# A table cast in the background of a diffusion trunk: its 96 pieces issued in two stretches instead of one

**Profile.** The page is one execution under the profiler, slowest core; times in us unless marked ns, Lnnn a source line. Parts: engine busy times, 40 slices in busy tenths (PEclk is TensorE's granted clock), DMA queues, the critical chain, the costliest instruction groups (busy, mean ns, idle before and its releaser), DMA issues.

```text
span 3045.5 us, 44768 instructions; the slowest of 8 cores (3022.5 to 3045.5 us)
## 1 busy us (share of the span) xinstructions
PE 2597.7 (85%) x13305; PEld 1236.7 (41%) x13305; DVE 1911.3 (63%) x5550; ACT 979.9 (32%) x1602; POOL 249.5 (8%) x357
## 2 busy tenths in 40 slices
PE   6777772764456899998899999999999999999997
PEld 2322241422224344444434445544444554444443
DVE  0153220698987578987458899847789983433334
ACT  2335432354535112433211144421124442211111
POOL 0222130211210000000000000000000000000000
PEclk8998776986568999999999999999999999999998
DMA  8989999698833977899977567876656787766662
GB/s 234 152 130 183 160 151 184 119 112 125 145 111 161 248 214 208 236 246 242 226 212 215 165 203 235 263 226 213 198 170 211 242 256 228 234 193 189 201 187 90
DMA packets 247642, 587.53 MB, mean 193 GB/s; under 512 B 14896, under 2 KB 148688, under 8 KB 217840
## 3 DMA queue, kind: packets, MB, share of 16 engines
q1 hardware_dynamic: 207840, 415.47, 46.7%
q0 software_dynamic: 39568, 169.20, 29.4%
HBM read 560.30 MB, written 158.37 MB: 236 GB/s over the span
## 4 chain that ended last, share of the span: by engine, by line
PE 63%; DMA 14%; DVE 13%; issue 6%; ACT 2%; SPq 1%; POOL 0%; another core or an unknown queue 0%; DVEq 0%; ACTq 0%; POOLq 0%
PE pp_psX L1519 24%; PE pp_psY L1530 24%; PE pp_psW L1508 3%; PE pp_psS L1486 2%; DMA sb_wk<-wk_scr 2%; PE pp_psX L772 2%; DMA sb_U<-u_scr 2%; PE pp_psW L523 2%; DMA sb_U<-peer_ut 2%; DMA sb_wqT<-w_qT 2%; PE pp_psX L756 1%; DMA x_scr<-sb_xo 1%; DVE sb_hotB L1723 1%; DMA sb_wr<-w_in 1%; PE pp_psX L801 1%
## 5 line engine op out<-in xcount | busy, mean ns | idle before, releaser
L1519 PE MATMUL pp_psX<-sb_h2T,sb_U 128*128 128x512 bf16 x4096 | 975.9, 381 | 52.9 <-DMA sb_U<-u_scr 49.8
L1530 PE MATMUL pp_psY<-sb_V,sb_P 128*128 128x512 bf16 x4096 | 967.7, 379 | 10.8 <-DVE sb_acc L1748 9.8
L1573 ACT ACTIVATE sb_gl<-pp_psX 128x512 bf16<-128x512 f32 x512 | 305.0, 597 | 1183.9 <-PE pp_psX L1519 1168.8
L1519 PEld LDWEIGHTS pp_psX<-sb_h2T,sb_U 128*128 128x128 bf16 x4096 | 393.1, 98 | 499.6 <-issue 67.6
L1530 PEld LDWEIGHTS pp_psY<-sb_V,sb_P 128*128 128x128 bf16 x4096 | 392.3, 98 | 453.8 <-issue 20.6
L1735 DVE TENSOR_TENSOR sb_P<-sb_gl,sb_Wc 128x512 bf16<-128x512 bf16 x512 | 216.2, 422 | 474.1 <-ACT sb_gl L1573 306.6
L1748 DVE TENSOR_TENSOR sb_acc<-pp_psY,sb_acc 128x512 f32<-128x512 f32 x480 | 329.5, 686 | 155.4 <-PE pp_psY L1530 152.5
L1565 ACT ACTIVATE sb_Wst<-pp_psW 128x512 bf16<-128x512 f32 x512 | 300.5, 596 | 312.7 <-PE pp_psW L1508 295.0
L1508 PE MATMUL pp_psW<-sb_hotA,sb_hotB 128*128 128x128 bf16 x2048 | 209.8, 229 | 21.5 <-DVE sb_hotB L1726 12.7
L1508 PEld LDWEIGHTS pp_psW<-sb_hotA,sb_hotB 128*128 128x128 bf16 x2048 | 160.9, 102 | 136.3 <-issue 46.1
L1723 DVE TENSOR_TENSOR sb_hotB<-sb_iota,sb_ijgT 128x1024 bf16<-128x1024 bf16 x256 | 184.1, 719 | 23.7 <-PE pp_psW L1508 23.4
(11 more groups left out here) (181 smaller groups left out, 2177.6 us busy)
## 6 DMA issues: line engine op xcount, KB each, us to landing
sb_U<-u_scr SPq DMA_DIRECT2D x240, 512.0 KB, 6.3
sb_V<-v_scr SPq DMA_DIRECT2D x120, 1024.0 KB, 6.8
gate_scr<-sb_Wst POOLq DMA_DIRECT2D x64, 1024.0 KB, 9.5
sb_Wc<-gate_scr SPq DMA_DIRECT2D x64, 1024.0 KB, 12.0
sb_wm<-w_mod SPq DMA_DIRECT2D x24, 1024.0 KB, 12.9
u_scr<-peer_ut POOLq DMA_DIRECT2D x48, 512.0 KB, 31.0
v_scr<-peer_vt POOLq DMA_DIRECT2D x48, 512.0 KB, 33.0
sb_wk<-wk_scr SPq DMA_DIRECT2D x16, 1024.0 KB, 12.2
```

Source lines behind the costliest of these rows:

```text
L1519: mm = pe.matmul(psX[n % 2][:], lhsT=U[n // 2 % NU][:, n % 2, kc, :], rhs=h2T[g % 2][:, kc, :], start=(kc == 0), stop=(kc == KC - 1))
L1530: mm = pe.matmul(psY[n % 2], lhsT=P[ch % 2][:, b, k * 128:(k + 1) * 128], rhs=V[(2 * ch + half) % 3][:, b, :], start=(b == 0), stop=(b == ...
L1573: S.then_inc(act.activation(out=gl[n % 3][:], in_=psX[n % 2][:], func=AF.Gelu_apprx_tanh), "gelu", n)
```

**Old kernel.**

| | before |
|---|---|
| time, median of 3 runs | 3034.39 us (3027.2 to 3310.66) |
| profiled execution | 3046.49 us |
| its span, slowest core (core 2) | 3045.5 us |
| spans of the 8 cores | 3022.5 to 3045.5 us |
| PE busy | 2597.7 us, 85% |
| DVE busy | 1911.3 us, 63% |
| ACT busy | 979.9 us, 32% |
| GpSimd's DMA queue (q0) | 169.20 MB, 29.4% of 16 engines' span |
| SyncE's DMA queue (q1) | 415.47 MB, 46.7% of 16 engines' span |
| chain that ended last | PE 63%, DMA 14%, DVE 13%, issue 6% |

**Computes.**

```python
def trunk_layer(x, mods, lw, attend, h0_f, h0_b):
    ...
    h = modulated_norm(x, g_mix, sh1, sc1)
    q, k, v, xr, yg = mixer_inputs(h, w_in, conv_w, conv_b)
    o_att = attend(q, k, v, attn_sink)
    o_rnn, hf, hb = rglru_mixer(xr, yg, rg_w_a, rg_b_a, rg_w_i, rg_b_i, rg_lambda, h0_f, h0_b)
    mix = jnp.concatenate([o_att, o_rnn.astype(o_att.dtype)], axis=-1)
    x = x + ga1 * jnp.einsum('bsm,md->bsd', mix, w_out)
    h2 = modulated_norm(x, g_ffn, sh2, sc2)
    x = x + ga2 * peer(h2, pq, psk, pu, pv)
    return x, k, v, hf, hb

# peer, for each block of 128 tokens: top-k routing over product keys, then
        u = jnp.take(u_tab, eid, axis=0)
        act = jax.nn.gelu(jnp.einsum('td,thkd->thk', xb, u).astype(jnp.float32))
        vv = jnp.take(v_tab, eid, axis=0)
        return jnp.einsum('thk,thkd->td', (g * act).astype(vv.dtype), vv)
```

**Change tried.** The 96 pieces, their order, their sizes and what waits for them stay as they are; the planned times at which they are issued change. Before, they were spaced evenly from 51.0 to 627.7 of the plan. Now the first 36 are spaced evenly from 51.0 to 281.3 (20 ahead of the latent output projection), none is issued from there to 379.3, and the other 60 are spaced from 379.3 to 704.2.

```diff
@@ pool_conv
             pieces = []
             for c in range(NCH):
                 pieces += [(0, p, c // 4) for p in range(4 * c, 4 * c + 4) if not CAST_U(p)]
                 pieces += [(1 + h, i, c // 4) for i in (2 * c, 2 * c + 1) if not CAST_V(i) for h in range(2)]
-            t0, t1 = PT[(0, "N", 1)], PT[(1, "out", 0)]
+            first = len(pieces) * 3 // 8
+            t0, t1 = PT[(0, "N", 1)], PT[(0, "out", 0)] - 20
+            t2, t3 = PT[(1, "N", 1)], PT[(1, "N2", 1)]
             for n, (tab, i, q) in enumerate(pieces):
-                yield t0 + (t1 - t0) * n / len(pieces)
+                yield t0 + (t1 - t0) * n / first if n < first else t2 + (t3 - t2) * (n - first) / (len(pieces) - first)
                 src, dst, r, col = (pu_d, u16_d, i // 2, i % 2) if tab == 0 else (pv_d, v16_d, i, tab - 1)
                 cols = slice(col * 2048, (col + 1) * 2048)
                 S.then_inc(pool.dma_start(out=dst[r, :, cols], in_=src[r * 128:(r + 1) * 128, cols]), f"tab{q}", by=16)
```

**Effect.** Change in run time: -1.1%.

| | before | after |
|---|---|---|
| time, median | 3034.39 us of 3 runs; 3045.81 with one more, taken beside the changed kernel | 3006.93 us (3004.03 to 3009.02, 4 runs) |
| ratio to before | | 0.9891, 95% interval 0.9866 to 0.9916 |
| profiled execution, spans of the 8 cores | 3022.5 to 3045.5 us | 2972.4 to 3006.4 us |
| PE busy, slowest core | 2597.7 us | 2595.0 us |
| DVE busy, slowest core | 1911.3 us | 1909.7 us |

The change takes 1.1% off, 33 us of about 3040 (3040 x 0.0109; by the interval 26 to 41 us). Bytes and TensorE's busy time are the same to 0.1%, so the time came out of waits.

A forecast was written before the change was run, and what follows sets the result against it. The prediction took transfers to set the pace at the latent unit's end, with the DMA engines busy throughout. It took 35 - 5 - 5 = 25 us off 3034 us, giving 3009 us, range 2980 to 3040 us.

The forecast's parts named there:

- The chain waits 44 us for a store and 45 us for a load: End of the latent unit: the chain waits 44.11 us for a token store, then 45.38 us for the key products' load.
- Nine pieces are issued in the stretch, and about two more are in flight; before that point little moves (36 pieces where 38 stood): Latent unit's end: nine cast pieces issued there, the last at 475.9 us, about two in flight; all move behind the context unit's norm.
- 38 us for eleven pieces, and more if a cast costs more; 35 us of it shorten the chain: Latent unit's end: eleven 512 KB pieces, 5.8 MB at 154 GB/s, take 38 us; 35 us come off the chain's 89 us.
- the mean byte: Pricing of the moved pieces: a cast costs what the queue's average byte does, at 154 GB/s; it may cost more.
- 5 us for slower weight loads beside the context unit: Beside the context unit pieces stand 11% denser; slower weight loads give back 5 us, VectorE being busy there, not the queue.
- 5 us for the last stores and first table loads: Before the expert stage: its last awaited stores and first table loads share the queue with the last pieces, costing 5 us.
- Slower, if the context unit's end lost as the latent unit's did: 3044 us: Context unit's end: last pieces hold up stores the expert stage awaits; 45 us lost against 35 us gained gives 3044 us.

**Why the prediction was right, and where its terms were off.**

The time was forecast at 3009 us with a range of 2980 to 3040 us, within 2%, as a gain of 25 us; measured were 3006.93 us and a gain of 33 us (ratio 0.9891, 0.9866 to 0.9916). The direction and the main mechanism held; three of the terms were mis-sized, and in part against each other, so that the time came out as close as this is partly luck.

**The main cause.** With no piece of the cast issued just ahead of and beside the latent output projection, one wait of TensorE went away. Its first routing matmul, which stands in its list within the context unit's first norm half, ahead of everything else of that unit, waited 56.5 us for the load of the key products before (mean of 8 cores) and 1.4 us after. The whole stretch, from the first matmul of the latent output projection to the last transpose of the context unit's first norm half, went from 123.4 to 66.4 us. Two kernels take the change apart. With its gap alone (no piece from 281.3 to 379.3 of the plan, and the later pieces crammed into the time up to their old end at 627.7) the stretch took 66.7 us; with the gap undone and only the later pieces spread out to 704.2, 123.5 us. In every kernel run here, those with some pieces or copies put back into the gap among them, the stretch was 65 to 67 us plus this wait:

| kernel | wait, us | stretch, us |
|---|---|---|
| before | 56.5 | 123.4 |
| changed | 1.4 | 66.4 |
| gap alone | 1.4 | 66.7 |
| later pieces spread, no gap | 56.8 | 123.5 |
| nine pieces over the gap | 16.2 | 83.1 |
| nine pieces in its front | 13.9 | 80.9 |
| nine pieces in its rear | 23.0 | 90.0 |
| eighteen uncast copies in it | 28.9 | 95.7 |

**"The chain waits 44 us for a store and 45 us for a load."** Right as a reading of what held the stretch, too large as the sum at stake: TensorE worked on while the store was under way, and stood idle in one wait of 53.4 us on that core. The Trainium skill, "DMA: Bandwidth & Descriptors", section "Issuing engines are not separate DMA queues", says that DMAs started by ScalarE, SyncE or GpSimd run on the same 16 DMA engines and interleave there. The traces agree: SyncE's token stores took 48.8 us to land (median, core 1) beside GpSimd's pieces before the change, and 3.1 us without them after it.

**"Nine pieces are issued in the stretch, and about two more are in flight; before that point little moves (36 pieces where 38 stood)."** This is the term that was mis-sized. The plan's times are only an order: GpSimd issues all that stands ahead of its next wait. On core 2 nine more pieces were issued from 382.7 to 399.6 us, and took 46.7 us (median) to land:

```profile
L628 POOL DMA_DIRECT2D u_scr<-peer_ut x5: 515/517/577, 382.7 to 399.6; - x5
L628 POOL DMA_DIRECT2D v_scr<-peer_vt x4: 515/539/561, 392.2 to 398.0; - x4
...
DMA to landing us min/median/max: 37.5/46.7/72.4
```

They landed in the first half of the stretch, which began at 418 us and ended at 539 us. When it began, 46 pieces had been issued before the change and 36 after it, and nine more followed within it against none: the change took away nineteen pieces, not eleven. Nine pieces put back at the place of those early ones alone cost the stretch 14.5 us, nine at the place of the later ones 23.6 us.

**"38 us for eleven pieces, and more if a cast costs more; 35 us of it shorten the chain."** The stretch gave 57 us, 22 us more. The price was about right, since 57 / 19 = 3.0 us, and 38 / 11 = 3.5 us; the count was wrong. But no single price holds: nine pieces cost 14 to 24 us, all nineteen 57 us, because the first ones use DMA time that the changed kernel leaves idle (share 0.48 from 400 to 500 us on core 2) and only what does not fit lengthens the wait. That more may be paid than "the mean byte", as the forecast also said, is so by bytes written: eighteen copies with the same bytes written for each, half the bytes read and no cast cost 29 us. Their share of the engines points to the bytes read and not to the cast.

**"5 us for slower weight loads beside the context unit."** None came. From its norm to its output projection the unit took 345.2 us before and 344.6 us after, and TensorE's wait for these loads was 4.3 and 3.3 us. The 6.1 us by which the whole unit became longer stand in its output projection (73.8 and 80.4 us) and belong to the next term. A denser stretch can cost, but later than this. Pieces issued in that part of the unit, by the traces, its time and its DMA share:

| kernel | pieces | us | DMA share |
|---|---|---|---|
| later pieces spread, no gap | 34 | 336.5 | 0.62 |
| nine pieces in the gap (three kernels) | 42 | 339.7 to 342.0 | 0.76 to 0.77 |
| before | 41 | 345.2 | 0.80 |
| changed | 49 | 344.6 | 0.83 |
| eighteen uncast copies in the gap | 49 | 350.1 | 0.86 |
| gap alone | 60 | 386.7 | 0.94 |

Up to 49 pieces the time moves by 14 us in all; eleven more than the changed kernel has cost 42 us. In that crammed kernel TensorE waited 25.4 us for weight loads, and on core 1 32.5 us for a copy of ScalarE that stands behind a wait of 37.6 us for a gate store; both kinds of transfer are issued in GpSimd's queue, with the pieces. The forecast's reason, that VectorE and not the queue is busy there, fits 49 pieces and not 60.

**"5 us for the last stores and first table loads."** This term was mis-sized too: it was 17.9 us. The stretch from the context unit's output projection to the first expert matmul took 116.4 us before and 134.3 us after. With no pieces there (the gap alone) it took 114.7 us, so the last pieces cause it. What they held up was not only what the prediction named. Gate stores of the route, core 1, the last eight after the change, and the last nine before it:

```profile
L1431 POOL DMA_DIRECT2D gate_scr<-sb_Wst x8: 531/552/562, 843.1 to 947.5; - x8
...
DMA to landing us min/median/max: 4.2/18.9/24.1
```

```profile
L1429 POOL DMA_DIRECT2D gate_scr<-sb_Wst x9: 531/538/589, 888.8 to 993.4; - x9
...
DMA to landing us min/median/max: 4.2/4.2/5.8
```

Two buffers hold the gates, ScalarE may fill one only when its store has landed, and TensorE's gate matmuls wait for ScalarE. The chain of waits of core 1 after the change has two such stores:

```profile
870.53 3.45 PE pp_psY L889 x8
878.12 24.14 DMA gate_scr<-sb_Wst
904.82 3.29 PE pp_psY L889 x8
...
912.78 17.41 DMA gate_scr<-sb_Wst
```

The first of them ends ahead of the output projection's last matmul (913.1 us on this core), so the loss is shared between projection and end. No run delayed the gate stores alone, but the wait for them goes with the loss over all kernels. Means of 8 cores; the last column is ScalarE's wait for gate stores from 60 us ahead of the projection's last matmul to the first expert matmul:

| kernel | pieces issued in it | stretch, us | gate stores land in, us (median) | ScalarE's wait, us |
|---|---|---|---|---|
| before | 0 | 116.4 | 4.2 | 0 |
| gap alone | 0 | 114.7 | 4.2 | 0 |
| later pieces spread, no gap | 7 | 114.9 | 6.9 | 2.6 |
| nine pieces in the gap (three kernels) | 9 | 125.1 to 126.6 | 11.3 to 12.3 | 14.3 to 15.2 |
| changed | 11 | 134.3 | 17.0 | 27.1 |
| eighteen uncast copies in the gap | 11 | 137.4 | 18.3 | 30.2 |

Seven pieces cost nothing and eleven 18 us. As at the latent end, the first ones find free DMA time: the share of this stretch was 0.41 before, 0.81 with seven and 0.98 with eleven.

**"Slower, if the context unit's end lost as the latent unit's did: 3044 us."** The loss is of that kind, with gate stores held up, at 18 us instead of 45.

**The sum.** Forecast 35 - 5 - 5 = 25 us; measured by stage 57 + 1 - 18 = 40 us, with 3 us more ahead of the latent end and 2 us in the expert stage, 44 us in the mean span of one execution each. Gain and loss were both taken too small, which is how the sum came near. Why the timed gain is 33 us and not 44 was not found out. It rests on three times of the kernel before, 3027.2, 3034.39 and 3057.23 us; thirteen times of the same kernel taken beside the experiments are 3039.5 to 3080.9 us, so the true gain may be nearer to the 44.

**What to carry to other kernels.**

Background transfers cost by where they land, not where they are issued: look for the foreground transfer that a fixed list waits for, count all pieces that share the engines with it, those issued ahead and still in flight included, and read the idle time from the engine's wait for it rather than from the length of the DMAs in the chain. Moving them is only worth it if the place they go to has free DMA time: here 57 us were gained, and crammed into the time up to their old end the same pieces gave 40 us back, spread over a longer one 17 us. Where they end matters as much as how dense they stand: those 17 us were all lost in the last stretch, where gate stores landed late beside the last eleven pieces. Transfers that share an issuing queue with the background can feel a denser one first: from 550 to 880 us on core 1, weight loads landed in 28.4 us (median) with the change and in 43.7 us crammed, gate stores in 20.2 and 26.6 us, but SyncE's token loads in 14.2 and 11.1 us. Another queue is no shelter, though: at the latent end SyncE's own stores took 48.8 us beside the pieces.

**What the runs showed of the hardware that was not expected.**

- The cost of background transfers was not additive: nine early pieces 14.5 us, nine late ones 23.6 us, all nineteen 57 us.
- Eighteen DMAs from f32 to f32, 512 KB read and written, cost the stretch 29 us; nineteen from f32 to bf16, 1 MB read and 512 KB written, 57 us. By an estimate from the queue's share of the engines (43.7% and 70.0% on core 1), such a DMA took all 16 engines 2.6 us uncast and 4.4 us cast.
- While TensorE waited, its granted clock fell: core 1 before the change, 475 to 500 us and 500 to 525 us, to 0.56 and 0.50 of full speed (0.50 is the lower of its two levels, 1.2 GHz; 1.00 the upper, 2.4 GHz). TensorE had worked 19.69 us of the 25 us ahead, at 0.86, and then 0.96 and 0.00 us. The changed kernel kept 0.80 and 1.00 in the same windows. The lines, before the change and then after (PE busy first, granted clock third from the end):

```profile
475.00:500.00 25.00, 0.96 (x8) 0.76 (x7) 0.00 (x0) 1.35 (x2) 0.00 (x0) 0.56 1.06 174
500.00:525.00 25.00, 0.00 (x0) 0.00 (x0) 0.00 (x0) 0.00 (x0) 0.00 (x0) 0.50 1.00 165
```

```profile
475.00:500.00 25.00, 15.39 (x95) 11.72 (x94) 6.95 (x45) 11.84 (x18) 5.40 (x9) 0.80 0.57 139
500.00:525.00 25.00, 22.20 (x148) 14.91 (x147) 18.25 (x123) 8.20 (x14) 4.85 (x10) 1.00 0.76 131
```

As the stretch at the latent end shrank by TensorE's wait for the key products (57.0 and 55.1 us), the clock accounts for at most the 2 us between them.
